# First pass over the experts written out, expert by expert, on every engine

**Profile.** One profiled execution on the slowest core, in us unless ns is written; L12 is line 12 of the kernel. 1 busy time (PEld: TensorE's weight loads), 2 busy tenths in 40 slices (PEclk: granted clock), 3 DMA queues, 4 the chain that ended last, 5 costly groups with the idle time before them and its releaser, 6 DMA issues.

```text
span 1581.2 us, 29775 instructions
## 1 busy us (share of the span) xinstructions
PE 1461.3 (92%) x12138; PEld 798.1 (50%) x12138; DVE 442.5 (28%) x886; ACT 220.1 (14%) x485; POOL 212.1 (13%) x418
## 2 busy tenths in 40 slices
PE   7878888999998989898998998989989989899997
PEld 6657764444445867665343452443534524435343
DVE  7997763000002496754100100001001000010000
ACT  2123121100001132220001101010011010110101
POOL 5743248300001223200000000000000000000000
PEclk9899899999999999997999999999999999999998
DMA  7211013454443421011897997979979979799894
GB/s 281 82 54 55 27 41 126 140 154 149 147 155 100 141 73 54 28 54 54 311 390 273 342 386 269 376 292 332 393 263 351 378 270 384 286 338 394 326 383 183
DMA packets 95445, 349.27 MB, mean 221 GB/s; under 512 B 10832, under 2 KB 10832, under 8 KB 95312
## 3 DMA queue, kind: packets, MB, share of 16 engines
q1 hardware_dynamic: 95312, 347.29, 59.8%
HBM read 346.20 MB, written 1.05 MB: 220 GB/s over the span
## 4 chain that ended last, share of the span: by engine, by line
PE 78%; DVE 16%; issue 3%; ACT 1%; POOL 1%; DMA 0%; ACTq 0%; DVEq 0%; POOLq 0%
PE ps L1126 30%; PE ps L1164 14%; PE ps L1015 9%; PE ps L1042 5%; PE ps L738 3%; PE ps L1087 2%; PE ps L1097 2%; PE ps L985 2%; DVE arena L1983 1%; PE ps L1141 1%; PE ps L877 1%; DVE arena L1965 1%; DVE arena L1966 1%; DVE arena L1862 1%; PE ps L995 1%
## 5 line engine op out<-in xcount | busy, mean ns | idle before, releaser
L1126 PE MATMUL ps<-ring,arena 128*32 128x512 f32 (+1 forms) x4608 | 479.8, 571 | 35.3 <-issue 29.1
L1126 PEld LDWEIGHTS ps<-ring,arena 128*32 128x32 f32 x4608 | 160.1, 112 | 342.2 <-issue 325.6
L1164 PE MATMUL ps<-ring,arena 128*32 128x256 f32 x4224 | 232.5, 379 | 0.0
L1164 PEld LDWEIGHTS ps<-ring,arena 128*32 128x32 f32 x4224 | 136.3, 110 | 92.0 <-issue 4.8
L1015 PE MATMUL ps<-ring,arena 128*128 128x512 f32 x352 | 154.7, 593 | 3.2 <-DVE arena L1739 1.8
L738 PE MATMUL ps<-arena,ring 128*128 128x256 f32 x576 | 131.7, 389 | 2.1 <-DVE arena L1739 2.1
L738 PEld LDWEIGHTS ps<-arena,ring 128*128 128x128 f32 x576 | 111.9, 196 | 22.9 <-issue 3.8
L2181 DVE TENSOR_TENSOR arena<-arena,ps 128x256 f32<-128x256 f32 (+1 forms) x72 | 26.6, 397 | 320.7 <-ACT arena L1500 320.7
L2175 DVE TENSOR_TENSOR x<-x,ps 128x512 f32<-128x512 f32 x36 | 24.8, 688 | 298.0 <-PE ps L1087 298.0
L1015 PEld LDWEIGHTS ps<-ring,arena 128*128 128x128 f32 x352 | 65.9, 190 | 82.7 <-issue 80.7
L1042 PE MATMUL ps<-ring,arena 128*128 128x512 f32 x176 | 77.4, 593 | 0.7 <-ACT arena L1477 0.7
(11 more groups left out here) (375 smaller groups left out, 1295.0 us busy)
## 6 DMA issues: line engine op xcount, KB each, us to landing
ring<-in_gu_moe SPq DMA_DIRECT2D x352, 512.0 KB, 6.2
ring<-in_d_moe SPq DMA_DIRECT2D x176, 512.0 KB, 6.9
ring<-in_mix_w SPq DMA_DIRECT2D x60, 516.0 KB, 4.3
ring<-in_gu_dense SPq DMA_DIRECT2D x44, 512.0 KB, 3.5
ring<-in_d_dense SPq DMA_DIRECT2D x22, 512.0 KB, 3.5
sw<-in_small_w SPq DMA_DIRECT2D x2, 928.0 KB, 10.4
x<-in_x SPq DMA_DIRECT2D x2, 512.0 KB, 4.1
out_x<-x SPq DMA_DIRECT2D x2, 512.0 KB, 3.9
```

The source lines that it names most:

```text
L1126: ins = mm(o, xgT[:, k, cols(g)], m, start=(k == 0), stop=(k == KT - 1))
L1164: ins = mm(ps[cols(j), 4 + g, 0:256], stationary(q, u, g), w[:, 256 * j:256 * j + 256], start=(u == 0), stop=(u == D_UNITS - 1))
```

**Old kernel.**

| what | before |
|---|---|
| median of three executions | 1586.08 us (1586.0 to 1588.79) |
| the profiled execution, its own time | 1582.96 us |
| its span in the trace | 1581.2 us |
| granted TensorE clock, mean | 0.965 of full speed |
| TensorE busy | 1461.3 us, 92% of the span |
| L1126, gate and up of the experts | 4608 matmuls, 479.8 us busy |
| L1164, down of the experts | 4224 matmuls, 232.5 us busy |
| VectorE busy, ScalarE busy | 442.5 us, 220.1 us |
| weights read, all layers | 346.20 MB from HBM |

**Reference program.**

```python
for layer in range(DEPTH):                      # DEPTH = 2
    ...
    x = x + mixed @ w_out[layer]
    h = rms_norm(x, ln_ffn[layer])
    if layer % 2 == 0:
        x = x + swiglu(h, ffn_w_gate[idx], ffn_w_up[idx], ffn_w_down[idx])
    else:
        x = x + moe_swiglu(h, ...)

def moe_swiglu(h, router_w, router_b, w_gate, w_up, w_down):
    logits = tokens @ router_w + router_b
    top_logit, top_idx = lax.top_k(logits, TOP_K)          # 2 of 8
    gates = jax.nn.softmax(top_logit, axis=-1)
    ...
    def expert_block(args):                                # D = 1024, D_FF = 2816
        xb, e = args
        return (jax.nn.silu(xb @ w_gate[e]) * (xb @ w_up[e])) @ w_down[e]
    ...
    return out                                             # sum over experts, weighted by the gates
```

**Patch.** In the first pass (`ps_no == 0`) the loops over the experts become Python loops, so that each engine's program holds the code of every expert one after the other, with constant addresses and constant wait values. The two passes for overfull experts keep their hardware loops. The order of the work on each engine, the buffers, the semaphores and the transfers are the same.

```diff
--- before.py
+++ after.py
@@ -682,7 +682,8 @@
                 for i in range(RING):
                     slot_read(EXPERTS_AT + (first - 1) * n + i)
                     expert_unit(gw, dw, i)
-                with sp.Fori(first, first + NE - 1) as e:
+
+                def expert(e):
                     gw, dw = weights(e - first)
                     for i in range(RING, n):
                         expert_used(sp, e - 1, EXPERT_UNITS[i - RING])
@@ -691,6 +692,13 @@
                     for i in range(RING):
                         expert_used(sp, e - 1, EXPERT_UNITS[n + i - RING])
                         expert_unit(gw, dw, i)
+
+                if ps_no == 0:
+                    for e in range(first, first + NE - 1):
+                        expert(e)
+                else:
+                    with sp.Fori(first, first + NE - 1) as e:
+                        expert(e)
                 gw, dw = weights(NE - 1)
                 for i in range(RING, n):
                     expert_used(sp, first + NE - 2, EXPERT_UNITS[i - RING])
@@ -1201,8 +1209,12 @@
                     down(v, 2, quad_rows(2))
 
                 gather(first - 1 + ps_no)
-                with pe.Fori(first, first + NE - 1) as e:
-                    expert(e, False)
+                if ps_no == 0:
+                    for e in range(first, first + NE - 1):
+                        expert(e, False)
+                else:
+                    with pe.Fori(first, first + NE - 1) as e:
+                        expert(e, False)
                 expert(first + NE - 1, True)
 
                 scatter(first + NE - 1 + ps_no, range(4), LAST_BANKS)
@@ -1500,8 +1512,7 @@
                         A(sil3[:, r, 0:n], ps[:, r, 0:n], ACT.Silu).then_inc(gate_ready.sem, 1)
 
                 def experts(first, ps_no):
-                    with act.Fori(first, first + NE) as e:
-                        v = e - 1
+                    def expert(v):
                         gates(v, 0)
                         turned_copy(v, 0)
                         gates(v, 1)
@@ -1515,6 +1526,13 @@
                                                ps[GROUP * j:GROUP * j + GROUP, 4 + g, 0:256])
                             if j % 2:
                                 ins.then_inc(ys_ready.sem, 1)
+
+                    if ps_no == 0:
+                        for e in range(first, first + NE):
+                            expert(e - 1)
+                    else:
+                        with act.Fori(first, first + NE) as e:
+                            expert(e - 1)
 
                 experts(1, 0)
                 act.wait_ge(router_d.sem, 2)
@@ -2187,7 +2205,8 @@
                     dve.memset(ys[0:CAP, hf * 512:(hf + 1) * 512], 0.0).then_inc(ys_ready.sem, 1)
                 if ps_no == 0:
                     count_overflow()
-                with dve.Fori(first, first + NE) as e:
+
+                def expert(e):
                     v, ve = e - 1, e - 1 + ps_no
                     for r in range(2):
                         dve.wait_ge(gat_full.sem, 2 * v + r + 1)
@@ -2200,6 +2219,13 @@
                     choose(e - first + 1, g_ready)
                     products(v, 1)
                     products(v, 2)
+
+                if ps_no == 0:
+                    for e in range(first, first + NE):
+                        expert(e)
+                else:
+                    with dve.Fori(first, first + NE) as e:
+                        expert(e)
                 add_pieces(first + NE - 1 + ps_no, range(4), LAST_BANKS)
 
             experts(1, 0)
```

**Estimate beforehand.** TensorE was taken to bound the expert stage; 29.1 us of pauses plus 14 us of slow starts made 43 us, say 44 with register waits, so likeliest 1542 us, range 1535 to 1556.

**After the run.** New time over old: 0.9693, so faster.

The changed kernel takes 1537.09 us (median of four executions, 1532.11 to 1539.24) against 1586.04 us before: a ratio of 0.9693, 95% interval 0.9667 to 0.9719, about 49 us less. The profiled execution took 1539.24 us, its span is 1537.4 us.

A forecast was written before the change was run, and what follows sets the result against it.

The forecast's parts named there:

- The pauses at the jumps go, 29.1 us: Expert stage, TensorE: removing the six jumps back removes six pauses of up to 5.0 us each, 29.1 us in all.
- The slow start behind each pause goes too, put at 2.3 us each, 14 us: First 96 gate and up matmuls behind each pause: their excess goes, about 6 times 2.3 us, or 14 us.
- The weights keep up: Expert weight reads: 34.6 MB over 97 us, 357 GB/s against 382 possible; waits for weights a few us at most.
- The way to a slower kernel that the prediction gave: Weight stream never refills the ring, 320 GB/s with code fetch: 108 us per expert, 1611 us total; chance of slower 0.03.
- The loops of the other engines are not on the path, and TensorE pauses nowhere but at the six starts: Expert stage: other engines' jumps are off the path, no gain counted; TensorE works without a pause except at six places.
- Waits worked out from registers, about 1 us: Waits in registers in the expert loops: a little gain, taking the sum from 43 to 44 us.

**Why the prediction was right, and where its sum was short.**

The main cause of the outcome is the six jumps back of TensorE's loop over seven experts. With TensorE alone written out the kernel took 1542.51 us against 1587.51, a ratio of 0.9718, so 45 us are that engine's, of 49 and 53 us in two measurements of the whole change (1537.09 against 1586.04 us, 1534.69 against 1587.3 us); with two experts in each round of the loop, and so two jumps and not six, only two pauses were left and the time was 1555.63 us. The expert stage below is the time from the first gate and up matmul of the first expert to the start of the last addition.

- *The pauses at the jumps go, 29.1 us.* Right. The wait at the starts of experts fell from 29.1 us to none. The start of the eighth expert, which the old loop reached without a jump, had shown it beforehand. The Trainium skill, "Runtime: NRT & Kernel Launch", section "Instruction fetch mechanics", says that instructions are fetched ahead in sequence only, and that a taken branch to code outside the current window waits for a fetch. The trace agrees as far as the place goes, 4.3 to 5.0 us at each of six jumps and none where the loop falls through. It agrees in the traffic too: the instruction queue moved 109 packets before, 101 with two jumps left and 97 or 98 with none, about two fewer for each jump taken away. That the wait ends with such a packet is the likeliest reading, but no run here isolates it.
- *The slow start behind each pause goes too, put at 2.3 us each, 14 us.* Right; it measured 2.45 us each, 14.7 us. What the old trace could not tell is whether the jump or the idle time made it. With no jump at all, but a pause of 5 us in which TensorE waited for GpSimd, the starts took 11.8 to 13.4 us and not 10.3, at a granted clock of 0.80 behind the first pause. A mean of 0.80 over 12 us means a part at 1.2 GHz and the rest at 2.4 GHz, and 12 x 0.20 = 2.4 us of full-speed work lost. The Trainium skill, "TensorE: Matmul & The Clock Gate", section "Part 1: The HAM clock gate (the "warmup" mystery)", has the clock set by how busy the engine has been; the run with pauses and no jumps agrees.
- *The weights keep up.* Right. The stream went from 333 to 360 GB/s in the middle of the expert stage, with no wait of TensorE for a ring slot, even with SyncE's own loop left in place. The way to a slower kernel that the prediction gave, a stream slowed to 320 GB/s by the fetch of new code, did not occur; no row stood behind that figure, and all instruction packets together came to 1.99 MB before and 1.85 MB after.
- *The loops of the other engines are not on the path, and TensorE pauses nowhere but at the six starts.* For ScalarE this step failed, and this is why the forecast of 1542 us lay 5 us above the measured 1537.09 (the second measurement of the same kernel gave 1534.69). The view of TensorE's waits before, from 780 to 1581 us, from which the six pauses were read, has a second line in the experts, seven waits for VectorE's product of Silu and up:

```profile
PE ps L1126 <- DVE arena L2181: 4.8, 7, 0.7
```

  The page of before had eight table loads at the Silu in ScalarE's loop. Writing ScalarE out took away seven of them, 1.28 us each; a load held the product back, and TensorE for 0.7 us ahead of the second part of gate and up, some 0.9 us in all. With ScalarE's loop put back into the changed kernel it took 1542.45 us against 1534.69 us, and the expert stage was 6.1 us longer. For SyncE and VectorE the step was right: the expert stage lasts 784.5 us with TensorE alone written out and 784.2 us with TensorE, SyncE and VectorE written out.
- *Waits worked out from registers, about 1 us.* Right in kind, and small: with constant waits the 96 matmuls behind the wait for VectorE's product took 10.51 us and not 10.59, or 0.6 us in seven experts.

The sum of the prediction, 44 us, thus equals what TensorE's part measured (44.3 us in the expert stage), and the rest is ScalarE's table. One number stays open: written out alone in the old kernel ScalarE gave 9 to 14 us in the timed executions, more than the 7 us that the traces account for, while the traced one gave 4.0 us in the expert stage. The granted clock of the whole executions points one way: it was 0.966 to 0.969 in the four quicker ones and 0.963 in the traced one, against 0.958 to 0.964 in the seven of the old kernel beside them. By an estimate, 0.003 more over 1575 us is worth about 5 us; where in the kernel it was won, no trace shows.

**What to carry to other kernels.**

Where an engine on the critical path runs a hardware loop with a long body, look for idle time at the start of the body that nothing releases, and compare it with a copy of the body that is reached without a jump: that copy is the forecast of the written-out loop. Price a pause of TensorE with the slow start behind it, here 4.8 us of pause and 2.45 us after it, each a mean of six; if the code can't be written out in full, two rounds in one body halve or better the number of jumps at the same price for each. And look in the body of ScalarE's loop for a table load that stands there once for each round though the function never changes.

**What the runs showed of the hardware.**

- The pause at a jump back of TensorE was 4.3 to 5.5 us in three kernels (six in the old kernel, six with ScalarE written out, two in the loop of pairs), and did not grow when the body was doubled. Each jump also went with about two further packets of instructions, of some 16 KB: 109 with six jumps, 101 with two, 97 or 98 with none.
- SyncE's jumps cost TensorE nothing: with SyncE looped and TensorE written out there was no wait for weights in the expert stage.
- ScalarE's loop held a table load in its body, so that each round had one of 1283 ns, where the written-out expert stage has one in all. The Trainium skill, "ScalarE activation tables: per-element evaluation and per-set limits", section "Table sets in the compiler and the runtime", says that the loads are placed per block; eight loads with the loop and one without agree. Of 1.28 us, 0.9 to 1.0 us reached TensorE.
- Behind a pause of 4.3 to 5.0 us TensorE lost about 2.4 us more to a lower granted clock, whatever made the pause: 29.1 us of pauses in six went with 14.7 us of slow starts, and 30.2 us with 14.0 us where the pause was made by hand. Short waits cost nothing of that kind: with TensorE alone written out seven waits of 0.7 us lie between 851 and 1471 us, and the granted clock is 1.00 there.
